# Router picks and ranks of the first four tiles computed during the projection of the last two, with the main index table built ahead of the overflow blocks

### What does this kernel compute?

```python
h = rms_norm(x, norm2_g) * (1 + sc2) + sh2          # 768 tokens in all, width 1024
x = x + g2 * hmoe(h, ...)

def hmoe(h, rg_w, rg_b, re_w, re_b, w1, w3, w2):    # 4 groups x 8 experts, hidden 512
    pg = jax.nn.softmax(hf @ rg_w + rg_b)
    gsel, gw = jnp.argmax(pg, axis=-1), jnp.max(pg, axis=-1)
    le = (hf @ re_w + re_b).reshape(n_tok, N_GROUPS, EXPERTS_PER_GROUP)[gsel]
    top_p, top_i = lax.top_k(jax.nn.softmax(le), 2)
    ...
    hid = jax.nn.silu(xb @ w1[e]) * (xb @ w3[e])    # xb: the tokens of expert e
    out[tokens of e] += (hid @ w2[e]) * wt
```

### What does the change do?

Four things are done.

- The picks of an expert (`select`) and the ranks and one-hot rows (`ranked`) are now functions of a range of tiles. Both run for tiles 0 to 3 between the residual of tile 4 and that of tile 5, and again for tiles 4 and 5 behind the last scores.
- On TensorE the rank matmuls of the first four tiles stand ahead of the transposes of tile 4, and their part of the index table between the two halves of the transposes of tile 5. Ranks and index table now accumulate in banks 3 and 0.
- The index table has two parts. The main one (32 columns) is built from the one-hot row of the rank (`rank16`) and the pick scaled by the token number (`picks16`), and needs no overflow count; it comes first, in 24 matmuls. The overflow one (24 columns) follows with the counts, in 12 matmuls, where before there were 12, 24 and 12 with 56 columns or rows.
- `first12`, `pos12` and the steps that made them are gone.

```diff
--- before.py
+++ after.py
@@ -1875,13 +1875,13 @@
         top[0] = base6
         NROUTE = 3 * NE + 8 + 1 + BLK + NBLK + 2 * NT + 1
-        idx_all = take(NBLK).bitcast(i32)
+        idx_all = take(NE).bitcast(i32)
...
-        put_all = take(NBLK).bitcast(i32)
+        put_all = take(NE).bitcast(i32)
...
@@ -1925,20 +1925,24 @@
         s8, t8, o1, o2 = (take(NT * 8).rearrange("p (t e) -> p t e", e=8) for _ in range(4))
         N2 = 2 * NT
         both_e = take(N2 * NE).rearrange("p (k t e) -> p k t e", k=2, t=NT)
-        tmp_e = arena[:, top6:top6 + N2 * NE].rearrange("p (n e) -> p n e", e=NE)
-        wrap = take(NBLK)
+        tmp_over = arena[:, top6:top6 + N2 * NE].rearrange("p (n e) -> p n e", e=NE)
+        tmp_pick = arena[:, free_v + NT_S * W:free_v + NT_S * W + N2 * NE].rearrange("p (n e) -> p n e", e=NE)
+        wrap = take(NE)
         lsel = take(NT * NE).rearrange("p (t e) -> p t e", e=NE)
         hits16 = take(NT * NE // 2).bitcast(f16).rearrange("p (t e) -> p t e", e=NE)
-        rank12, first12, excl12, pos12, low12, base12 = (take(N2) for _ in range(6))
+        rank12, low12, main12, over12, excl12, block12 = (take(N2) for _ in range(6))
         level = take(N2 * (TOK // BLK - 1)).rearrange("p (n m) -> p n m", n=N2)
         rank16 = take(N2 * BLK // 2).bitcast(f16).rearrange("p (n s) -> p n s", n=N2)
-        block16 = take(N2 * NBLK // 2).bitcast(f16).rearrange("p (n b) -> p n b", n=N2)
+        block16 = take(N2 * MAX_OVER // 2).bitcast(f16).rearrange("p (n b) -> p n b", n=N2)
+        picks16 = take(N2 * NE // 2).bitcast(f16).rearrange("p (n e) -> p n e", n=N2)
...
+        EARLY, LATE = slice(0, NT_S), slice(NT_S, NT)
...
@@ -1981,8 +1985,8 @@
             weights(1, 2)
             sp.wait_ge(sem("list_ready"), 1)
             sp.dma_start(over_dram, lst_i[0:MAX_OVER, :]).then_inc(sem("list_out"), 16)
-            sp.dma_start(slot_dram.rearrange("(b s) o -> b (s o)", s=BLK), over_idx[NE:NBLK]).then_inc(sem("list_out"), 16)
-            sp.dma_start(put_dram.rearrange("(b s) o -> b (s o)", s=2 * BLK), over_put[NE:NBLK]).then_inc(sem("list_out"), 16)
+            sp.dma_start(slot_dram.rearrange("(b s) o -> b (s o)", s=BLK), over_idx[0:MAX_OVER]).then_inc(sem("list_out"), 16)
+            sp.dma_start(put_dram.rearrange("(b s) o -> b (s o)", s=2 * BLK), over_put[0:MAX_OVER]).then_inc(sem("list_out"), 16)
             weights(2, 2)
         def pool_phase5(pool):
@@ -2061,11 +2065,70 @@
                 nc.vector.scalar_tensor_tensor(logit[:, t, :], bank[2][:, 64 * (t % 2):64 * (t % 2) + 36], stat5[:, t, 2:3],
                                                cst[:, group(t), :], ALU.mult, ALU.add).then_inc(sem("logit_ready"), 1)
+            def b(ap, shape):
+                return ap.unsqueeze(len(ap.shape)).to_broadcast(shape)
+            def by_pick(ap):
+                return ap.rearrange("p (k t) -> p k t", k=2)
+            def first_max(one_hot, top_v, values, tmp, width, ts):
+                shape = [P, ts.stop - ts.start, width]
+                own.link(nc.vector.tensor_reduce(top_v[:, ts], values[:, ts], AX, ALU.max))
+                own.link(nc.vector.tensor_tensor(tmp[:, ts], values[:, ts], b(top_v[:, ts], shape), ALU.is_equal))
+                own.link(nc.vector.tensor_tensor(tmp[:, ts], tmp[:, ts], fall_row[:, 0:width].unsqueeze(1).to_broadcast(shape), ALU.mult))
+                own.link(nc.vector.tensor_reduce(pk[:, ts], tmp[:, ts], AX, ALU.max))
+                own.link(nc.vector.tensor_tensor(one_hot[:, ts], tmp[:, ts], b(pk[:, ts], shape), ALU.is_equal))
+            pg = logit[:, :, 0:NG]
+            def select(ts):
+                n = ts.stop - ts.start
+                dve.wait_ge(sem("logit_ready"), ts.stop)
+                first_max(og, gm, pg, tg, NG, ts)
+                le = logit[:, ts, NG:].rearrange("p t (g e) -> p t g e", g=NG)
+                own.link(nc.vector.tensor_tensor(lsel[:, ts].rearrange("p t (g e) -> p t g e", g=NG), le, b(og[:, ts], [P, n, NG, EPG]), ALU.mult))
+                own.link(nc.vector.tensor_reduce(s8[:, ts], lsel[:, ts].rearrange("p t (g e) -> p t e g", g=NG), AX, ALU.add))
+                first_max(o1, m1, s8, t8, EPG, ts)
+                own.link(nc.vector.scalar_tensor_tensor(s8[:, ts], o1[:, ts], -1e30, s8[:, ts], ALU.mult, ALU.add))
+                first_max(o2, m2, s8, t8, EPG, ts)
+                for k, o8 in ((0, o1), (1, o2)):
+                    own.link(nc.vector.tensor_tensor(both_e[:, k, ts].rearrange("p t (g e) -> p t g e", g=NG), b(og[:, ts], [P, n, NG, EPG]),
+                                                     o8[:, ts].unsqueeze(2).to_broadcast([P, n, NG, EPG]), ALU.mult))
+                nc.vector.tensor_tensor(hits16[:, ts], both_e[:, 0, ts], both_e[:, 1, ts], ALU.add).then_inc(sem("hits_ready"), 1)
+            def ranked(ts, turn):
+                n = ts.stop - ts.start
+                every = [P, 2, n, NE]
+                tmp = tmp_pick.rearrange("p (k t) e -> p k t e", k=2)[:, :, ts]
+                rank, low, main = (by_pick(a)[:, :, ts] for a in (rank12, low12, main12))
+                lvl = level.rearrange("p (k t) m -> p k t m", k=2)[:, :, ts]
+                dve.wait_ge(sem("rank_mm"), turn)
+                own.link(nc.vector.tensor_tensor(tmp, both_e[:, :, ts], bank[3][:, ts.start * NE:ts.stop * NE].rearrange("p (t e) -> p t e", e=NE)
+                                                 .unsqueeze(1).to_broadcast(every), ALU.mult))
+                own.link(nc.vector.tensor_reduce(rank, tmp, AX, ALU.add))
+                levels = [P, 2, n, TOK // BLK - 1]
+                own.link(nc.vector.tensor_tensor(lvl, rank.unsqueeze(3).to_broadcast(levels),
+                                                 first_row[:, 1:TOK // BLK].unsqueeze(1).unsqueeze(1).to_broadcast(levels), ALU.is_ge))
+                own.link(nc.vector.tensor_reduce(low, lvl, AX, ALU.add))
+                own.link(nc.vector.scalar_tensor_tensor(low, low, -float(BLK), rank, ALU.mult, ALU.add))
+                nc.vector.tensor_tensor(rank16.rearrange("p (k t) s -> p k t s", k=2)[:, :, ts], low.unsqueeze(3).to_broadcast([P, 2, n, BLK]),
+                                        rank_row.unsqueeze(1).unsqueeze(1).to_broadcast([P, 2, n, BLK]), ALU.is_equal).then_inc(sem("rank16_ready"), 1)
+                own.link(nc.vector.scalar_tensor_tensor(main, rank, float(BLK), by_pick(token_row)[:, :, ts], ALU.is_lt, ALU.mult))
+                nc.vector.tensor_tensor(picks16.rearrange("p (k t) e -> p k t e", k=2)[:, :, ts], both_e[:, :, ts],
+                                        main.unsqueeze(3).to_broadcast(every), ALU.mult).then_inc(sem("picks16_ready"), 1)
             for t in range(1, NT):
                 residual(dve, own, t)
                 scores(t - 1)
+                if t == NT_S:
+                    select(EARLY)
                 if t < NT - 1:
                     norm(dve, own, t)
+                if t == NT_S:
+                    ranked(EARLY, 1)
             t = NT - 1
             dve.wait_ge(sem("h2_out0"), 48)
             dve.wait_ge(sem("x2_ready"), 2 * NT)
@@ -2074,74 +2137,32 @@
             own.link(nc.vector.reciprocal(stat5[:, t, 2:3], stat5[:, t, 3:4]))
             nc.vector.scalar_tensor_tensor(h2[t % 2], h2[0], stat5[:, t, 2:3], ss_row[:, group(t), 0, :], ALU.mult, ALU.add).then_inc(sem("h2_ready"), 1)
             scores(NT - 1)
...
-            own.link(nc.vector.tensor_copy(cnt_col[0:NE], bank[3][0:NE, 0:1]))
+            select(LATE)
+            ranked(LATE, 2)
+            dve.wait_ge(sem("idx_mm"), 1)
+            own.link(nc.vector.tensor_scalar(wrap[0:BLK], bank[0][0:BLK, 0:NE], float(-TOK), float(-TOK), ALU.is_ge, ALU.mult))
+            nc.vector.scalar_tensor_tensor(idx_all[0:BLK], bank[0][0:BLK, 0:NE], float(2 * TOK), wrap[0:BLK], ALU.add, ALU.add).then_inc(sem("idx_ready"), 1)
+            nc.vector.tensor_scalar(put_all, bank[0][:, 0:NE], 2.0, half_place, ALU.mult, ALU.add).then_inc(sem("put_ready"), 1)
+            dve.wait_ge(sem("rank_mm"), 3)
+            own.link(nc.vector.tensor_copy(cnt_col[0:NE], bank[7][0:NE, 0:1]))
             own.link(nc.vector.tensor_scalar(over_lvl, thresholds, cnt_col[0:NE], None, ALU.is_lt))
             own.link(nc.vector.tensor_reduce(over_col[0:NE], over_lvl, AX, ALU.add))
             nc.vector.tensor_scalar(over16, ones16[0:NE], over_col[0:NE], None, ALU.mult).then_inc(sem("over_ready"), 1)
-            picked(rank12, bank[2][:, 0:NT * NE].rearrange("p (t e) -> p t e", e=NE).unsqueeze(1).to_broadcast([P, 2, NT, NE]))
...
-            nc.vector.tensor_tensor(rank16, rank16, token_row.unsqueeze(2).to_broadcast([P, N2, BLK]), ALU.mult).then_inc(sem("rank16_ready"), 1)
+            own.link(nc.vector.tensor_tensor(block12, rank12, low12, ALU.subtract))
+            own.link(nc.vector.scalar_tensor_tensor(over12, rank12, float(BLK), token_row, ALU.is_ge, ALU.mult))
             dve.wait_ge(sem("excl_mm"), 1)
```

(86 more changed lines are left out.)

12 lines of the change are left out of this document (removed).

### Where does the old version spend its time?

The page is one execution under the profiler, slowest core; times in us unless marked ns, Lnnn a source line. Parts: engine busy times, 40 slices in busy tenths (PEclk is TensorE's granted clock), DMA queues, the critical chain, the costliest instruction groups (busy, mean ns, idle before and its releaser), DMA issues.

```text
span 1362.3 us, 29631 instructions
## 1 busy us (share of the span) xinstructions
PE 1162.7 (85%) x13063; PEld 721.1 (53%) x13063; DVE 416.6 (31%) x726; ACT 347.9 (26%) x749; POOL 280.0 (21%) x254
## 2 busy tenths in 40 slices
PE   4899999999996889988799939998877778778855
PEld 3465555564455778878655525554444444444432
DVE  2100044435655555665446360000000000000017
ACT  3210024443332555566422111010010010100002
POOL 0100002312245434367331001111111111111000
PEclk8999999999997999999999969998899998998897
DMA  9895141223254221230408079999999999999975
GB/s 316 290 338 207 31 139 63 78 85 107 95 172 114 50 50 28 50 81 4 179 32 324 31 283 381 390 394 405 401 396 406 400 404 404 396 396 402 414 284 223
DMA packets 82025, 314.74 MB, mean 231 GB/s; under 512 B 13808, under 2 KB 28488, under 8 KB 65150
## 3 DMA queue, kind: packets, MB, share of 16 engines
q1 hardware_dynamic: 75862, 298.96, 59.2%
q0 software_dynamic: 5120, 12.59, 2.6%
q10 hardware_dynamic: 936, 1.61, 0.3%
HBM read 291.58 MB, written 25.74 MB: 233 GB/s over the span
## 4 chain that ended last, share of the span: by engine, by line
PE 28%; DMA 27%; DVE 5%; ACT 4%; issue 2%; SPq 1%; POOL 0%; DVEq 0%; POOLq 0%; ACTq 0%
DMA arena<-in_exp_w 26%; PE bank L1568 10%; PE bank L2455 6%; PE bank L1838 6%; PE bank L2473 2%; PE bank L1592 2%; SPq L2309 1%; DVE arena L1449 1%; PE bank L2194 1%; DMA arena<-pick_out 1%; PE bank L2442 1%; DVE arena L1436 1%; ACT arena L1278 1%; DVE arena L2560 0%; PE bank L2577 0%
## 5 line engine op out<-in xcount | busy, mean ns | idle before, releaser
L2455 PE MATMUL bank<-arena 128*64 128x256 f32 x2048 | 253.6, 405 | 72.6 <-DMA arena<-in_exp_w 59.8
L888 PE MATMUL bank<-arena 128*128 128x512 f32 (+1 forms) x736 | 256.2, 496 | 4.1 <-DVE arena L488 2.0
L2455 PEld LDWEIGHTS bank<-arena 128*64 128x64 f32 x2048 | 157.9, 146 | 178.3 <-DMA arena<-in_exp_w 69.5
L1568 PE MATMUL bank<-arena 64*64 64x64 f16 (+3 forms) x7184 | 199.2, 217 | 37.0 <-issue 13.2
L1568 PEld LDWEIGHTS bank<-arena 64*64 64x64 f32 (+2 forms) x7184 | 177.3, 124 | 64.1 <-issue 36.5
L888 PEld LDWEIGHTS bank<-arena 128*128 128x128 f32 x736 | 133.8, 189 | 100.3 <-issue 86.1
L2473 PE MATMUL bank<-arena 128*64 128x512 f32 x512 | 116.9, 598 | 16.6 <-ACT arena L2399 16.6
L2421 DVE TENSOR_TENSOR arena<-bank,arena 128x256 f32<-128x256 f32 x32 | 13.6, 425 | 305.6 <-PE bank L2455 305.6
L2346 POOL DMA_INDIRECT arena<-h_scratch,arena x32 | 30.7, 960 | 363.3 <-PE bank L2442 267.2
L1838 PE MATMUL bank<-arena 128*128 128x512 f32 x192 | 86.4, 597 | 0.0
L2473 PEld LDWEIGHTS bank<-arena 128*64 128x64 f32 x512 | 34.0, 136 | 77.4 <-issue 54.7
(11 more groups left out here) (262 smaller groups left out, 1276.5 us busy)
## 6 DMA issues: line engine op xcount, KB each, us to landing
arena<-in_exp_w SPq DMA_DIRECT2D x96, 2048.0 KB, 44.8
arena<-in_ada_w SPq DMA_DIRECT2D x12, 2048.0 KB
arena<-in_w_in SPq DMA_DIRECT2D x11, 1024.0 KB, 6.6
direction_scratch<-arena SPq DMA_DIRECT2D x6, 1536.0 KB, 6.1
arena<-direction_scratch SPq DMA_DIRECT2D x24, 384.0 KB, 5.6
arena<-pick_out SPq DMA_DIRECT2D x6, 1024.0 KB, 10.3
arena<-in_x_sample SPq DMA_DIRECT2D x8, 512.0 KB, 5.0
arena<-in_w_out SPq DMA_DIRECT2D x8, 512.0 KB, 7.1
```

What stands on the lines that cost most here:

```text
L888: return nc.tensor.matmul(bank[i % 3][:, 0:GR[p] * GW], w[:, k, :], hT[:, k, PART[p]], start=(k == 0), stop=(k == KD - 1))
L1568: return nc.tensor.matmul(out, lhsT, r, start=start, stop=True, skip_group_check=True)
L2455: ins = nc.tensor.matmul(bank[b + 2 * c.s][BLK * n:BLK * n + BLK, 0:HALF], xT[c.s][:, j, :], slot[c.w][:, j, n * HALF:(n + 1) * HALF], sta ...
```

### What were the times without the change?

| | |
|---|---|
| median of 3 runs | 1367.01 us (1366.73 to 1368.69) |
| the profiled execution's own time | 1364.02 us |
| its span in the profile | 1362.3 us |
| busy: TensorE matmul, VectorE, ScalarE, GpSimd | 85%, 31%, 26%, 21% of the span |
| mean DMA rate | 231 GB/s over the span |
| chain that ended last | PE 28%, DMA 27% (26% of the span the expert weights), DVE 5% |

### Faster or slower?

Run time stayed within half a per cent, down by 0.46%.

| | before | after |
|---|---|---|
| median of 21 runs | 1367.02 us (1361.13 to 1370.25) | 1360.39 us (1355.32 to 1364.75) |
| ratio, 95% interval | | 0.9954 (0.9943 to 0.9965) |
| span in the profile | 1362.3 us | 1355.6 us |
| the profiled execution's own time | 1364.02 us | 1357.33 us |

The change saves 0.46% of the time, 6.6 us between the medians.

What follows compares the result with a forecast made beforehand. VectorE's chain of short steps was taken to bound the kernel up to the first gather, then the expert weight stream; 3.5 us of its hole plus 0.7 us behind it, about 4 of 1367 us, gave 1363.0 us, range 1360.8 to 1366.2.

Steps and rivals of the forecast that it cites:

- the hole of 118 GB/s: Weight stream between 810 and 818 us: 118 GB/s where 427 had been seen, worth 5.8 us; ends when slot 2's last matrix is issued.
- The last routing step: VectorE's routing end, at 812.42 us before: expected at about 809 us, 3.5 us earlier, through fewer sums, position steps and narrower blocks.
- The early rank matmuls: TensorE's rank matmuls moved ahead: expected to lose 0.6 us, already counted in the last routing step's 3.5 us.
- the picks are bound by the number of steps: VectorE's picks, 791.2 to 797.0 us for six tiles: 24 steps of over 0.2 us, so two tiles save about 1 us.
- The first expert's slot: Expert 0 was to free its first slot near 815.5 us instead of 821.46 us, so the queue already holds work.
- The main table: Main index table, no longer waiting for counts and overflow blocks: expected at 801 us instead of 807.9 us, 7 us earlier.
- The sum: Whole gain of about 4 us of 1367: 3.5 us of the hole plus 0.7 us behind it.
- 0.7 us behind it: Slow stream slices behind the hole, up to 821.5 us, put at under 1 us: 0.7 us expected to be gained there.
- The other side: Rival: early picks and ranks delay residual and projection, gathers meet a full queue; 1368 us, no chance of its own given.

### Why the prediction came out as it did

**What bounds the kernel: right in the main.** The prediction said that behind the routing (the choice of two experts for each token) the stream of expert weights sets the time, and that only a hole in it can be won. The stream ran at 399 GB/s before and 400 after from 840 to 1280 us, and the hole of 118 GB/s between 810 and 818 us became 327 GB/s. But a part of the gain, told next, came outside the hole.

**The main cause of the measured gain.** The weights of an expert are three matrices of 2 MB, and three experts' weights have room at a time, in slots 0 to 2. The stage meant here runs from VectorE's last residual of the projection to the load of the picked rows behind the expert stage. Before, the stream stood nearly still until the third matrix of slot 2 was issued behind the last routing step, 27.1 to 27.2 us behind that residual. Now it is issued at 21.8 to 22.1 us, and the wait that ends last is another one: the queue runs short until the first expert frees its slot for the fourth expert's weights, at 32.1 to 32.5 us. The stage fell from 535.24 and 535.56 us to 531.65 and 531.64 us, by 3.6 to 3.9 us. Of these, about 2.7 us are the hole: over the first 40 us behind the residual 355 and 358 GB/s were moved where it had been 328 and 331, and 27 GB/s over 40 us are 2.7 us of a stream of 400 GB/s. The other 1 us builds up in the long stretch behind, and its cause is open. The six traces with the changed code, those with a part of the change taken back among them, all have such a remainder, 0.4 to 1.7 us by the same working.

Both moments must move for the hole to shrink. With the picks and ranks of all six tiles put back behind the last scores, matrix and slot came 3.5 to 3.7 and 2.9 to 3.3 us later than in the changed kernel, the first 40 us had 323 GB/s, and the stage took 535.15 us. With only the three steps put behind the overflow blocks that write the main table (the token numbers by which the gathers fetch each expert's rows), slot 2's matrix stayed early (21.33 us), the first slot came free at 35.46 us, the first 40 us had 322 GB/s, and the stage took 534.50 us. So the early matrix alone does not shrink the hole. The early slot with a matrix as late as before was not tried.

**The last routing step, predicted 3.5 us earlier: too small.** It came 4.9 us earlier and the matrix behind it 5.1 us. The early rank matmuls, priced at 0.6 us, cost less: from the residual of the last but one tile's second half (768.60 us before, 767.29 us after) to that of the last tile's (786.79 and 785.66 us) were 18.19 and 18.37 us, 0.2 us more. The early picks and ranks did hold VectorE back between the two, as its residual of the last tile's first half came 12.6 us behind the former and not 8.7, but VectorE then caught up in its wait for TensorE, which fell from 8.04 to 4.39 us. With all tiles late, the new order and the narrower overflow blocks kept, the matrix was issued at 25.57 us: these two are worth 1.6 us, and the early tiles the other 3.5 to 3.7 us. That the picks are bound by the number of steps was right, though not the count: the trace has 21 steps and not 24, and they went from 5.8 to 4.6 us for two tiles instead of six, 1.2 us where about 1 us was predicted. The ranks had nine steps before, not ten. The Trainium skill's page "VectorE: DVE Perf Modes", in its section on the TRN2 errata, gives each instruction on SBUF a fixed extra cost that counts the less the larger the operand; the trace agrees, with 0.21 us for 48 elements a partition and 0.17 to 0.18 us for 16.

**The first expert's slot, predicted 6 us earlier: this step failed.** It came 2.2 us earlier in the first pair of traces and 1.7 us in the second. The main table was 8.1 us earlier (predicted 7), but I carried the first gather's 4.1 us over unchanged. Issued 8 us earlier it meets the weights, and took 10.2 us; so of 8.1 us only 2.1 reached TensorE. The first gather took 4.1 us in both traces of the kernel before, when the queue ran empty; 9.1 us with all tiles late; 10.2 to 10.8 us in four runs with weights flowing; and 7.8 us with a matrix held back until it had landed. The trace of the kernel before held the price already: its 32 gathers took 9.2 us from issue to landing at the median, and only the first two, with 3.8 us at the median, were short. The Trainium skill's page "DMA: Bandwidth & Descriptors", section "Issuing engines are not separate DMA queues", says that transfers of all issuing engines run on the same 16 DMA engines and interleave. These numbers agree: while the early gather was in flight, the stream fell to 293 and 358 GB/s in two windows of 2 us. Which transfer yields to which, packet by packet, no run here shows.

**The sum, predicted 4 us.** It was made of 3.5 us of the hole and 0.7 us behind it. For the stage it was near (3.6 to 3.9 us), but by luck: the routing ended 1.4 us earlier than predicted, the slot came free about 4 us later, and 1 us came from the long stretch, where the sum had nothing. The prediction took slot 2's matrix as the only limit and treated the slot as out of the way; with the slot at 32.5 us the stream waited for it, which is the dip to 253 GB/s from 818 to 822 us.

**The time, predicted 1363.0 us, range 1360.8 to 1366.2; measured 1360.39.** The step that put the time below the range is the sum: it held the hole alone and put everything outside the stage at nothing, without a reason. Of the 6.6 us between the medians the traces place 3.6 to 3.9 us in this stage. The other 2.7 to 3 us are not located, and their cause stays open. In the second series of runs, with the changed kernel at 1363.02 us beside 1367.87 us, a ratio of 0.9966 (0.9955 to 0.9977), the rest was 1.0 to 1.3 us, and the median agreed with the predicted one. Beside the same 1367.87 us, the kernels with all tiles late and with the main table's steps last were 2.0 and 2.5 us faster with a stage only 0.1 to 1.1 us shorter, so they have a rest of 1.4 to 1.9 us too. It does not hang on the early tiles, if it is not chance: two medians of the kernel before, taken side by side, were 1.3 us apart. What stands outside the stage differs from execution to execution by more than that: the last residual began between 785.66 and 793.42 us in eight traces, and the piece behind the load of the picked rows lasted 40.3 and 39.2 us in two traces of the kernel before, 38.3 and 39.7 us in two of the changed one. Eight traces can't tell a small constant gain there from chance. The range was too narrow at its lower end for a kernel whose single executions spread over 9 us (1355.32 to 1364.75).

**The other side, at 1368 us.** The prediction named as the way to a slower kernel that early work holds back the projection and that gathers compete with a full queue. The first cost 0.2 us. The second happened, with 6 us on the first gather, and only reduced the gain; so the wait that the sum left out stood in the prediction, as a rival.

### What carries over to other kernels?

Where a bandwidth-bound stream has a hole, list every wait that a later issue depends on, and move the one behind the first as well: the hole shrinks only to the second wait, and half of a change may show nothing without the other half. Price a transfer that you move by what will flow beside it at its new place, not by its duration at the old one; look in the same trace for transfers of its kind that already run beside such traffic, as 30 of the 32 gathers did here. And a transfer sped up by holding the stream back is paid for by the stream, as the gather of 7.8 us was with a stage 1.2 us longer.

### What did the runs show of the hardware?

A gather of 64 rows of 4 KB took 4.1 us beside an emptying queue and 10.2 to 10.8 us beside weights at 290 to 430 GB/s. In return the stream slowed: the changed kernel moved 293 and 358 GB/s in the last two full windows of 2 us before the rows reached TensorE, where the kernel before, with no gather in flight yet, had 426 GB/s at the time of the first of them.

The first expert's 64 matmuls on w1 and w3 took 8.6 to 10.1 us in all traces against 7.08 us for the second expert's. In the kernel before, the granted clock was 0.50 (1.2 GHz) from 798 to 818 us, after TensorE had been busy for 1.77 of 10 us in the routing, and 1.00 (2.4 GHz) from 822 to 830 us. With TensorE busy throughout, 14 matmuls fell into the 2 us from 818 us on, at 0.50, and 22 into the 2 us from 820 us on, at 0.99. So a part of the way to the first expert's slot goes at the lower clock, and the length of these 64 matmuls differed by 1.5 us from trace to trace.
